# A tenth place for expert weights and single buffers for expert rows in a two-layer mixture-of-experts block

**Trace summary.** How to read it: one execution, slowest core, us unless ns; L and a number is a source line. 1 busy time by engine, 2 the same in 40 slices (tenths; PEclk the granted TensorE clock), 3 DMA queues, 4 the chain that set the end, 5 groups by cost and what they waited for, 6 DMA issues and landing times.

```text
span 1462.1 us, 16614 instructions
## 1 busy us (share of the span) xinstructions
PE 1230.1 (84%) x6357; PEld 694.8 (48%) x6357; DVE 458.2 (31%) x950; ACT 338.1 (23%) x850; POOL 197.0 (13%) x267
## 2 busy tenths in 40 slices
PE   3899889899989989977997774699888959987771
PEld 1465454555445554455554442453455446544430
DVE  0104467533227860051111111321364341110104
ACT  3212276210022300041111111313253221111103
POOL 1000012100022301001211111125001011111101
PEclk9999999999999999988999998699999979999996
DMA  9985400276930125246999995933312559999993
GB/s 329 366 305 183 173 29 1 96 264 253 340 109 0 58 115 197 115 173 247 378 418 420 419 418 226 347 70 42 130 59 88 182 177 378 417 419 420 420 374 139
DMA packets 94494, 339.77 MB, mean 232 GB/s; under 512 B 12768, under 2 KB 16550, under 8 KB 69729
## 3 DMA queue, kind: packets, MB, share of 16 engines
q1 hardware_dynamic: 71296, 296.89, 52.0%
q0 software_dynamic: 16240, 35.08, 8.0%
q10 hardware_dynamic: 6897, 6.97, 1.4%
HBM read 336.69 MB, written 23.18 MB: 246 GB/s over the span
## 4 chain that ended last, share of the span: by engine, by line
PE 57%; DMA 18%; DVE 6%; ACT 3%; issue 2%; POOL 1%; ACTq 0%; DVEq 0%; POOLq 0%; SPq 0%
PE bank L780 52%; DMA ring<-in_moe_w_down_dram 17%; PE bank L784 4%; PE bank L811 1%; DMA arena<-expert_rows 1%; DVE arena L2247 1%; DVE arena L2249 1%; ACT ring L1768 0%; DMA hT<-rows,scr 0%; DVE xR L2251 0%; DMA expert_rows<-arena,scr 0%; POOL arena L2397 0%; ACT hT L1444 0%; ACT rstd L1418 0%; DVE arena L2269 0%
## 5 line engine op out<-in xcount | busy, mean ns | idle before, releaser
L780 PE MATMUL bank<-ring,arena 128*64 128x256 f32 (+4 forms) x2976 | 482.6, 434 | 64.4 <-DMA ring<-in_moe_w_down_dram 23.5
L780 PEld LDWEIGHTS bank<-ring,arena 128*64 128x64 f32 (+1 forms) x2976 | 247.2, 145 | 261.7 <-issue 147.2
L780 PE MATMUL bank<-hT,ring 128*128 128x384 f32 (+2 forms) x904 | 304.5, 498 | 6.4 <-ACT hT L1444 6.4
L780 PEld LDWEIGHTS bank<-hT,ring 128*128 128x128 f32 (+1 forms) x904 | 174.0, 194 | 134.6 <-issue 16.6
L2222 DVE TENSOR_TENSOR hT<-hT,bank 128x256 f32<-128x256 f32 x32 | 13.5, 421 | 279.4 <-ACT hT L1656 279.4
L780 PE MATMUL bank<-arena 128*64 128x32 bf16 (+9 forms) x560 | 76.5, 356 | 12.8 <-DVE arena L2195 4.5
L784 PE MATMUL bank<-cst,arena 128*128 128x128 f32 (+3 forms) x207 | 36.2, 335 | 60.7 <-ACT arena L1431 37.3
L780 PE MATMUL bank<-arena,ring 128*128 128x256 f32 (+3 forms) x272 | 63.1, 385 | 12.1 <-DVE ring L2083 7.0
L1656 ACT ACTIVATE hT<-bank 128x256 f32<-128x256 f32 x32 | 12.3, 384 | 260.9 <-PE bank L780 260.9
L784 PE MATMUL bank<-cst,hT 128*128 128x128 f32 x368 | 61.1, 301 | 12.2 <-DMA hT<-rows,scr 12.2
L784 PEld LDWEIGHTS bank<-cst,hT 128*128 128x128 f32 x368 | 47.4, 190 | 48.9 <-issue 35.9
(11 more groups left out here) (287 smaller groups left out, 1152.4 us busy)
## 6 DMA issues: line engine op xcount, KB each, us to landing
ring<-in_moe_w_gate_dram SPq DMA_DIRECT2D x30, 2048.0 KB, 19.6
ring<-in_moe_w_up_dram SPq DMA_DIRECT2D x30, 2048.0 KB, 21.5
ring<-in_moe_w_down_dram SPq DMA_DIRECT2D x30, 2048.0 KB, 22.4
ring<-in_w_ada_dram SPq DMA_DIRECT2D x24, 2048.0 KB, 14.7
ring<-in_ev_w_in_dram SPq DMA_DIRECT2D x11, 2048.0 KB, 11.5
ring<-in_ev_w_out_dram SPq DMA_DIRECT2D x4, 2048.0 KB, 15.1
arena<-expert_rows POOLq DMA_DIRECT2D x6, 1024.0 KB, 7.0
ring<-in_od_w_in_dram SPq DMA_DIRECT2D x3, 2048.0 KB, 21.0
```

The costliest lines, as they stand in the source:

```text
L780: return nc.tensor.matmul(out, lhsT, rhs, start=start, stop=stop_, skip_group_check=True)
```

**Old kernel.**

| what | value |
|---|---|
| median of 3 runs | 1463.18 us (1462.31 to 1465.86) |
| profiled execution: its own time / its span | 1463.94 us / 1462.1 us |
| TensorE matmul busy | 1230.1 us (84%) |
| DMA moved over the span | 339.77 MB, mean 232 GB/s |
| chain that ended last, largest shares | PE bank L780 52%; DMA ring<-in_moe_w_down_dram 17% |
| expert blocks issued in a ring place | 30 gate, 30 up, 30 down, 2048 KB each |

**Computes.**

```python
def hier_moe(h, w_gr, b_gr, w_er, b_er, w_gate, w_up, w_down):
    b, L, D = h.shape
    n_tok = b * L
    t = h.reshape(n_tok, D)
    g_prob = jax.nn.softmax((t @ w_gr).astype(jnp.float32) + b_gr.astype(jnp.float32), axis=-1)
    g_w, g_idx = lax.top_k(g_prob, 1)
    ...
    e_w, e_idx = lax.top_k(e_prob, MOE_TOPK)
    weights = g_w * e_w / jnp.sum(e_w, axis=-1, keepdims=True)
    expert = g_idx * MOE_PER_GROUP + e_idx
    combine = jnp.zeros((n_tok, MOE_EXPERTS), jnp.float32).at[jnp.arange(n_tok)[:, None], expert].add(weights)
    hid = jax.nn.silu(jnp.einsum('td,edf->tef', t, w_gate)) * jnp.einsum('td,edf->tef', t, w_up)
    out = jnp.einsum('tef,efd->td', hid * combine[..., None].astype(hid.dtype), w_down)
    return out.reshape(b, L, D).astype(h.dtype)
```

**Change tried.** A place `late` is added in the upper part of the area where the router keeps its rows and scratch values. It takes the gate weights of pair 3 and is loaded once per layer, after `rows_out` and after the router's last output (`stores`). Gate weights of later pairs alternate between the two gate places of the ring by the pair's parity; up and down weights stay where they were. The order of the first loads after the router becomes: late (gate 3), gate 4, up 3, gate 5, up 4, down 3, down 4, up 5, each with the wait that `next_load` works out; from gate 6 on the order is as before. To make room, the turned rows (`xsT`), the hidden values (`hidT`) and the output rows (`ob`) have one buffer in place of two, with the waits that this needs, and the scatter's table moves.

```diff
         xs = hview[:, 0:2048].rearrange("p (b n) -> p b n", b=2)
         sg = hview[:, 2048:2560].rearrange("p (b n) -> p b n", b=2)
         hid = hview[:, 2560:3072].rearrange("p (b n) -> p b n", b=2)
-        xsT, hidT, ob = area(0, 2, D), area(2048, 2, HID), area(2560, 2, D)
+        xsT, ob, hidT = area(0, D), area(D, D), area(18528, HID)
         htok = area(0, NT, D)
         onehots = [area(at, NT, T // 2).bitcast(BF16) for at in (3072, 3968)]
         rmask = area(3648, NT, E)
...
         tokin, tilestart = small[:, E + ROUNDS:E + ROUNDS + 1], small[:, E + ROUNDS + 1:E + ROUNDS + 1 + NT]
         tie = small[:, E + ROUNDS + 1 + NT:E + ROUNDS + 1 + NT + PERG]
         tbli = scr[:, 512:608].bitcast(I32)
-        scati = rsc[:, 1100:1196].bitcast(I32)
+        scati = area(18432, 96).bitcast(I32)
+        late = area(2048, SLOT)
         idxc = scr[:, 608:612].bitcast(I32)
         ysw = scr[:, 612:618]
 
...
                 return s[:, 0:8 * 416].rearrange("p (k n) -> p k n", k=8)
             return s.rearrange("p (k n) -> p k n", k=4 if b[0] == "wout" else 8)
 
-        def ring_turn(n):
-
-            return n if isinstance(n, int) and n < AHEAD else n - 1
+        def gate_place(n, b):
+
+            return (ring[:, 3 * b * SLOT:(3 * b + 1) * SLOT] if not isinstance(n, int) or n > 3
+                    else (ring[:, 0:SLOT], ring[:, 3 * SLOT:4 * SLOT], ahead[0], late)[n])
+
+        def gate_full(eng, l, n, b):
+
+            if isinstance(n, int) and n in (2, 3):
+                eng.wait_ge(S(("afull%d_0", "late%d")[n - 2] % l), 16)
+            else:
+                eng.wait_ge(S("efull%d_%d" % (l, 3 * b)), (16 if n < 2 else 8 * (n - b)) if isinstance(n, int) else 8 * (n - b))
 
         def expert_part(s, part):
 
...
             if s is None:
                 eng.wait_ge(S("afull%d_%d" % (l, part)), 16)
             else:
-                m = ring_turn(n)
+                m = n if isinstance(n, int) and n < AHEAD else n - 1
                 eng.wait_ge(S("efull%d_%d" % (l, 3 * s + part)), 16 * ((m - s) // 2 + 1) if isinstance(n, int) else 8 * (m - s) + 16)
 
         def trips(eng, l):
...
                     sp.wait_ge(done, LAST_USE[LOADS[last]] + 1)
                 sp.dma_start(halves(expert_part(m, part)), expert_source(l, m, part)).then_inc(S("efull%d_%d" % (l, s)), 16)
 
-            def next_load(l, m, s, pair, parts):
-
-                gone = m - 1 if isinstance(m, int) and m < AHEAD + 2 else m
-                for part in parts:
-                    sp.wait_ge(S(("g_done%d", "gu_done%d", "down_done%d")[part] % l), gone)
-                    sp.dma_start(halves(expert_part(s, part)), expert_source(l, pair, part)).then_inc(S("efull%d_%d" % (l, 3 * s + part)), 16)
+            def late_load(l):
+                sp.wait_ge(S("rows_out"), 16 * NT * (l + 1))
+                sp.wait_ge(S("stores"), l + 1)
+                sp.dma_start(halves(late), expert_source(l, 3, 0)).then_inc(S("late%d" % l), 16)
+
+            def next_load(l, n, s, pair, part):
+
+                gone = n - 2 - (1 if isinstance(n, int) and n < (6, 5, 5)[part] else 0)
+                sp.wait_ge(S(("g_done%d", "gu_done%d", "down_done%d")[part] % l), gone + 1)
+                sp.dma_start(halves(expert_part(s, part)), expert_source(l, pair, part)).then_inc(S("efull%d_%d" % (l, 3 * s + part)), 16)
 
             def expert_loads(l):
                 if l == 0:
...
                     for part in (1, 2):
                         first_load(l, 0, part)
                 ahead_load(l, 2)
-                up, down = (0, 1), (2,)
-                next_load(l, 2, 0, 3, up)
-                next_load(l, 3, 1, 4, up)
-                next_load(l, 2, 0, 3, down)
-                next_load(l, 3, 1, 4, down)
-                next_load(l, 4, 0, 5, up)
+                late_load(l)
+                next_load(l, 4, 0, 4, 0)
+                next_load(l, 3, 0, 3, 1)
+                next_load(l, 5, 1, 5, 0)
+                next_load(l, 4, 1, 4, 1)
+                next_load(l, 3, 0, 3, 2)
+                next_load(l, 4, 1, 4, 2)
+                next_load(l, 5, 0, 5, 1)
                 r = trips(sp, l)
                 with sp.Fori(2, r - 1) as i:
                     for b in range(2):
-                        next_load(l, 2 * i + b + 1, 1 - b, (2 * i + b + 2) % PAIRS, up)
-                        next_load(l, 2 * i + b, b, (2 * i + b + 1) % PAIRS, down)
-                next_load(l, 2 * r - 2, 0, PAIRS - 1, down)
+                        k = 2 * i + b
+                        next_load(l, k + 2, b, (k + 2) % PAIRS, 0)
+                        next_load(l, k + 2, 1 - b, (k + 2) % PAIRS, 1)
+                        next_load(l, k + 1, b, (k + 1) % PAIRS, 2)
+                next_load(l, 2 * r - 1, 0, PAIRS - 1, 2)
                 return r
 
             n1 = len(FIRST)
...
                     pe.wait_ge(s["x_dve"], n + 1)
                     if not (isinstance(n, int) and n < 2):
                         pe.wait_ge(s["hid"], n - 1)
-                    x = xsT[:, b, :].rearrange("p (k m) -> p k m", k=KD)
+                    x = xsT.rearrange("p (k m) -> p k m", k=KD)
                     for part, ready in enumerate(("g_done", "gu_done")):
-                        expert_full(pe, l, n, rs, part)
-                        w = expert_part(rs, part).rearrange("p (e k n) -> p e k n", e=2, n=HID)
+                        if part == 0:
+                            gate_full(pe, l, n, b)
+                            w = gate_place(n, b)
+                        else:
+                            expert_full(pe, l, n, rs, part)
+                            w = expert_part(rs, part)
+                        w = w.rearrange("p (e k n) -> p e k n", e=2, n=HID)
                         for k in range(KD):
                             for e in range(2):
                                 last = mm(banks[2 + b][e * CAP:(e + 1) * CAP, part * HID:(part + 1) * HID],
...
                         pe.wait_ge(s["d_act"], n)
                         pe.wait_ge(s["d_dve"], n)
                     w = expert_part(rs, 2).rearrange("p (e k n) -> p e k n", e=2, n=D)
-                    x = hidT[:, b, :].rearrange("p (k m) -> p k m", k=2)
+                    x = hidT.rearrange("p (k m) -> p k m", k=2)
                     for half in range(2):
                         for k in range(2):
                             for e in range(2):
...
 
                 def take_rows(n, b):
                     act.wait_ge(s["x_ps"], n + 1)
-                    A_(xsT[:, b, 0:512], banks[0][:, :], ACT.Copy).then_inc(s["x_act"], 1)
+                    A_(xsT[:, 0:512], banks[0][:, :], ACT.Copy).then_inc(s["x_act"], 1)
 
                 def take_gate(n, b):
                     act.wait_ge(s["gu_done"], n + 1)
...
 
                 def take_hidden(n, b):
                     act.wait_ge(s["ht_done"], n + 1)
-                    if not (isinstance(n, int) and n < 2):
-                        act.wait_ge(s["down_done"], n - 1)
-                    A_(hidT[:, b, :], banks[4][:, 0:HID], ACT.Copy).then_inc(s["ht_act"], 1)
+                    if not (isinstance(n, int) and n < 1):
+                        act.wait_ge(s["down_done"], n)
+                    A_(hidT, banks[4][:, 0:HID], ACT.Copy).then_inc(s["ht_act"], 1)
 
                 def take_down(n, b, stored):
                     act.wait_ge(s["down_done"], n + 1)
-                    act.wait_ge(S("stored%d_%d" % (l, b)), stored)
-                    A_(ob[:, b, 0:512], banks[5][:, :], ACT.Copy).then_inc(s["d_act"], 1)
+                    act.wait_ge(S("stored%d_%d" % (l, 1 - b)), stored)
+                    A_(ob[:, 0:512], banks[5][:, :], ACT.Copy).then_inc(s["d_act"], 1)
 
                 take_rows(0, 0)
                 take_gate(0, 0)
...
                         n = 2 * i + 1 + b
                         take_gate(n, 1 - b)
                         take_rows(n + 1, b)
-                        take_down(n - 1, b, 16 * i)
+                        take_down(n - 1, b, 16 * (i + b))
                         take_hidden(n, 1 - b)
                 n = 2 * r - 1
                 take_gate(n, 1)
                 take_down(n - 1, 0, 16 * (r - 1))
                 take_hidden(n, 1)
-                take_down(n, 1, 16 * (r - 1))
+                take_down(n, 1, 16 * r)
                 A_(spare, eps[:, 0:1], ACT.Sqrt)
 
                 def weigh(t):
...
 
                 def take_rows(n, b):
                     dve.wait_ge(s["x_ps"], n + 1)
-                    COPY(xsT[:, b, 512:1024], banks[1][:, :]).then_inc(s["x_dve"], 1)
+                    COPY(xsT[:, 512:1024], banks[1][:, :]).then_inc(s["x_dve"], 1)
 
                 def take_up(n, b):
                     dve.wait_ge(s["silu"], n + 1)
...
 
                 def take_down(n, b, stored):
                     dve.wait_ge(s["down_done"], n + 1)
-                    dve.wait_ge(S("stored%d_%d" % (l, b)), stored)
```

(9 more changed lines are left out.)

**Effect.** Change in run time: +0.77%.

The changed kernel takes 1476.01 us (median of 5 runs, 1472.32 to 1476.43) against 1463.40 us before: a ratio of 1.0077, with a 95% interval of 1.0062 to 1.0091. It is 12.6 us slower. Bytes (339.77 MB) and matmuls (6357) are the same, and TensorE's busy time hardly moved (1230.1 us before, 1232.5 us after): the time went into waiting.

A forecast was written before the change was run, and what follows sets the result against it. Each layer's expert stage was taken to end by its weight stream, so DMA idle time before it counts: 3.5 us more gap, 1 us gather and 0.3 us output copy per layer, 2 x 4.8 = about 9 us, giving 1471.5 us (1462 to 1477).

The forecast's parts named there:

- The stage ends by its weight stream, so DMA idle time ahead of it is what counts: Each layer's expert stage: DMA is full from about 710 us; the stage ends when 39 loads after the router have passed.
- The late gate waits cost more than the late load fills: Start of each layer's expert stage: DMA gaps sum to 20.5 us against 17 us before, 3.5 us more per layer.
- the 9.9 us of the forecast: Issue after the router: first load at about 671.8 us before, gate 4 at 681.7 us after the change.
- the gate part of pair 0 as half of its 8.80 us: Kernel before: the first load after the router waits for this half, so about 671.8 us, data near 674 us.
- The second gap: After up 3, gate 5 waits for `g_done` 3, 693.9 us, which leaves another 1.5 us or so without weights.
- The late load and the first gather collide: The late load starts with the first gather, whose 3.31 us may grow by 1 us and shift every release.
- Single buffers cost next to nothing: Single buffers for turned rows and hidden values cost nothing; the last output copy waits for a scatter, perhaps 0.3 us.
- The sum: Both layers together: 2 x 4.8 = about 9 us slower, predicted time 1471.5 us; chance of slower 0.73.
- the first gap: From about 660 us: 14 us without weights before; after, 24 us less 5 us of late load, 19 us.
- the prediction's strongest way to the other side: Later waits swallow the extra gap, 5 us moved forward count in full: 1463 - 10 = 1453 us; faster 0.10.

**Why the prediction was right, and where two of its terms were mis-sized.**

The prediction said that the kernel becomes slower, because each layer's expert stage ends when its stream of weights has passed and the change leaves the DMA engines idle for longer before that stream runs without gaps. It gave 1471.5 us, in a range of 1462 to 1477 us; the kernel took 1476.01 us, 12.6 us more than before, where 8.3 us were forecast.

**The main cause.** In each of the two layers the change makes the weight stream lose about 6 us (from the first gather to pair 14's down part layer 0 took 233.3 us in place of 227.7 us, layer 1 235.0 us in place of 229.1 us), by two things that add up. The larger: the new 2 MB load of pair 3's gate weights is issued about 1 us ahead of the first gather of token rows, and delays it. The gather landed 7.3 us after its issue in place of 3.3 us, and TensorE's first transposes waited 10.0 us for it in place of 6.1 us; with the load put behind the gather, and nothing else changed, the kernel took 1468.56 us, so this costs 3.7 us a layer. The smaller: the load order and its waits. Pair 4's gate load waits for pair 1's gate part, though its place is free after pair 0's, and holds up the loads behind it; with that wait and the one of pair 5's gate set to when the places are free, and nothing else, the kernel took 1472.48 us: 1.8 us a layer. With both mended it took 1464.69 us, as much as before (ratio 1.0008, interval 0.9999 to 1.0017).

**Step by step.**

- *The stage ends by its weight stream, so DMA idle time ahead of it is what counts: right.* Over 80 us of layer 0 the DMA engines idled 5.3 us more than before; with both mended 0.4 us less, and the time was that of before.
- *The late gate waits cost more than the late load fills: right in mechanism, mis-sized.* Forecast were 3.5 us a layer, measured 1.8 to 2.0 us. With the late load put behind the first gather, the next load was issued 20.6 us after that gather; in the kernel before, the first load was issued 11.5 us after it. That is 9.05 us later, not the 9.9 us of the forecast. The forecast had taken the gate part of pair 0 as half of its 8.80 us; the granted clock was 0.50 (1.2 GHz) until 670 us, after TensorE had idled for the gather, and 0.92 from 670 to 675 us, so the gate part took more than half, and the kernel before issued its first load at 672.75 us, not at 671.8 us. This is 0.85 us of the error of about 1.6 us. The second gap, which waits for the place of pair 5's gate weights, was put at 1.5 us, though the forecast's own rows give 2.2 us (place free at 693.9 us, data 2.2 us later, the two loads ahead over at 693.9 us); with the late load behind the gather the DMA engines idled 1.9 us there. The rest of the error is not traced.
- *The late load and the first gather collide: named, but sized at 1 us a layer, where 3.7 us were measured.* The prediction let the gather grow by a third; it more than doubled, from 3.3 to 7.3 us, and landed 0.3 us after the late load (issue at 660.55 us, 8.2 us to landing). By 666 us 1.56 MB of the load's 2.10 MB had moved and nothing of the gather, so in effect it waited for three quarters of the load. The load itself lost little: issued behind the gather it took 7.6 us. This is the step that failed most. The Trainium skill says, in "DMA: Bandwidth & Descriptors", section "Issuing engines are not separate DMA queues", that DMAs started by different engines run on the same 16 DMA engines and interleave. This trace agrees as far as both move packets from 666 us on; even turns for the short one it doesn't show, with nothing of the gather moved before that, and 4.0 us lost by the gather and 0.6 us by the load.
- *Single buffers cost next to nothing: right.* Alone in the kernel before they gave 1464.54 us (ratio 1.0007, interval 0.9997 to 1.0016). TensorE's fixed order already keeps the uses of turned rows and hidden values apart; only layer 1's last output copy waits, 0.8 us, for the scatter ahead of it.
- *The sum*: 2 x (3.5 + 1 + 0.3) = 9.6 us, given as about 9, against 2 x (1.8 + 3.7) = 11 us by the runs and at most about 1 us for the single buffers, which the runs do not tell from nothing. The forecast of 1471.5 us lies only 8.3 us above the 1463.18 us known then. One term too large and one too small made up for each other in part, so that the total came near is partly luck.

**Why the tenth place gains nothing even when nothing goes wrong.** With both causes gone, the stream was 2.0 MB ahead at 700 us, one load, and 0.2 MB ahead at 730 us. The new place is filled once a layer and never again. Before, the place of pair 3's gate was filled anew at 706.15 us; with the change the ring's places for pairs 4 and 5 are used up by then, and no load is issued between about 702 and 709.62 us. A load ahead of the first gap is paid back in the next ones, since the number of places that the loop refills is as it was. So the prediction's strongest way to the other side, the 5 us counting in full for 1453 us, was nearly 12 us off even with both costs removed.

**What to carry to other kernels.**

A place that is filled once moves one load forward; it shortens a stream that bounds the stage only if the lead is still there when the stream stops running dry, so follow the releases up to that point before counting the gain. Before moving a large transfer into an idle stretch of the DMA engines, look for what starts in that stretch: a short transfer that everything waits for can lose more there than the large one gains (4.0 us were lost here by a gather issued 1.2 us behind the load, and next to nothing by one issued 1.3 us ahead of it). In an in-order queue of loads, one wait that is a step too late holds up every load behind it, also those whose places are free.

**What the runs showed of the hardware that was not expected.**

A gather of one tile of token rows takes 3.3 us from issue to landing alone. Issued about 1 us behind one 2 MB load, it landed just after the load did. In layer 0 of the changed kernel the load landed at 668.7 us (660.55 + 8.2) and the gather at 669.0 us (661.71 + 7.3); in layer 1 at 1204.4 us (1196.29 + 8.1) and 1204.6 us (1197.39 + 7.2). With the late load behind the first gather it is the third gather that meets it: the load landed at 670.5 us (662.92 + 7.6), the gather at 671.1 us (666.02 + 5.1). The second gather of that run was issued at 661.64 us, 1.3 us ahead of the load, and landed after 3.4 us, 5.5 us ahead of the load's landing. In each of these cases the one issued first landed first.

The DMA view of the changed kernel shows this by queue (packets, MB, share of the 16 engines), first from 660 to 666 us, then from 666 to 670 us. Queue q1 has the load; q0 has the gathers, and is the only one that moves packets in the kernel before while its first two gathers are under way:

```profile
q1 hardware_dynamic: 190, 1.56, 75.0%
...
q1 hardware_dynamic: 82, 0.54, 32.1%
q0 software_dynamic: 288, 0.41, 27.5%
```

Until 666 us nothing of the gather moves, 4.3 us after its issue; in the kernel before, its first packets move 1.8 us after its issue. What holds them back is open.

The granted clock dips in the tail of a layer, and not in the same layer each time: in the kernel before it was 0.73 at 890 to 895 us, and pair 14's down part took 5.35 us; in layer 1 of the same run the same part took 3.65 us. After, it is layer 1 that has the dip, and with the two gate waits mended both layers have it (5.35 us each). Timelines of TensorE, before and then after:

```profile
888.90 5.35 PE L780 MATMUL bank<-ring,arena 128*64 128x512 f32 x16 [2.35 <-DMA ring<-in_moe_w_down_dram]
...
1422.56 3.65 PE L780 MATMUL bank<-ring,arena 128*64 128x512 f32 x16 [2.06 <-DMA ring<-in_moe_w_down_dram]
```

```profile
894.98 3.65 PE L797 MATMUL bank<-ring,arena 128*64 128x512 f32 x16 [2.40 <-DMA ring<-in_moe_w_down_dram]
...
1432.35 5.33 PE L797 MATMUL bank<-ring,arena 128*64 128x512 f32 x16 [2.08 <-DMA ring<-in_moe_w_down_dram]
```

These 1.7 us make the change look cheaper in layer 0 and dearer in layer 1 than it is, if a layer is measured to its end; a stretch that ends ahead of the dip is the safer guide.
